# Expert FFN: weights chunked as 512 columns of gate or of up in turn, activation 512 wide

### Which function is being tuned?

```python
def expert_block(args):                  # 128 tokens of one expert
    x_i, e = args
    gu = x_i @ w_gate_up[e] + b_gate_up[e]        # (128,1024)@(1024,2048)
    gate, up = jnp.split(gu, 2, axis=-1)
    gate = jnp.minimum(gate, 7.0)
    up = jnp.clip(up, -7.0, 7.0)
    act = (up + 1.0) * (gate * jax.nn.sigmoid(1.702 * gate))
    return act @ w_down[e] + b_down[e]            # (128,1024)@(1024,1024)
# top 4 of 32 experts for each of 1024 tokens; weighted sum into y
x = x + gt2 * y
out = rmsnorm(x, final_g)
```

### What does the change do?

A chunk of weights is now 512 columns of gate (even chunks) or of up (odd chunks). A unit still has 24 products of 512 columns. Only the units of up yield an activation, 512 columns wide; it is turned by 4 transposes in the next unit, and a second product of 24 products (four steps of 128) follows at that unit's end. The order of the pieces of weights is a table by unit. Gate and up are loaded in 2 transfers of 1 MB a chunk. The last round is written apart and loads no weights for a further expert. The last stage's constants are loaded during the end of the experts' stage into the weights' buffers; the gate row and combine weights are stored in DRAM earlier and come back in the same way.

```diff
+def columns_of(c):
+    at = c % 2 * FF + c // 2 * HC          # HC = 512
+    return slice(at, at + HC)
 def load_gu(m, sp, e, c, b, half, done):
-    for g in range(2):
-        src = w[bass.ds(e, 1), :, k, g, c * FC:(c + 1) * FC].rearrange("a p k n -> p (a k) n")
-        sp.dma_start(m.gu_raw[:, b, k, g], src).then_inc(done, 16)
+    src = w[bass.ds(e, 1), :, k, columns_of(c)].rearrange("a p k n -> p (a k) n")
+    sp.dma_start(m.gu_raw[:, b, k], src).then_inc(done, 16)
...
+        PIECES = {False: [g_(0, 1, 2, 3), g_(0, 1, 2, 3) + d_(0, 1, 2, 3), g_(0, 1, 2, 3), g_(0, 1, 2, 3) + d_(4, 5, 6, 7)],
+                  True: [g_(0), g_(1, 2, 3) + d_(0, 1), g_(0) + d_(2, 3), g_(1, 2, 3), g_(0), g_(1, 2, 3) + d_(4, 5), g_(0) + d_(6, 7), g_(1, 2, 3)]}
...
-            def turn_a(n):
-                pe.wait_ge(activated, n + 2)
-                pe.wait_ge(a_lo_done, n + 1)
-                for k in range(KD):
+            def turn_a(w):
+                pe.wait_ge(activated, w + 2)
+                pe.wait_ge(a_lo_done, w + 1)
+                for k in range(HF):                # HF = 4
...
-                        if k == (TURN_A_K if l else 3):
-                            after_first(pe, r, l, lambda: turn_a(n - 1))
+                        if whole and k == TURN_A_K:        # whole = pc % 2 == 1
+                            after_first(pe, r, l, lambda: turn_a(w))
...
-                            for g in range(2):
-                                ins = pe.matmul(p_gu[:, l % 2, g], pick[:, g], m.bias_hl[:, c * FC:(c + 1) * FC], start=False, stop=False)
+                            ins = pe.matmul(p_gu[:, l % 2], pick[:, c % 2], m.bias_hl[:, c // 2 * HC:(c // 2 + 1) * HC], start=False, stop=False)
...
-                    after_first(pe, r, l, lambda: down(n - 1, q4 + (pc if l else -1), B + 2, pc, ps))
+                    if whole:
+                        if l:
+                            down(w, q8 + HF * (pc // 2), B + 2, ps, pc == 1, pc == CH - 1)
+                        else:
+                            after_first(pe, r, l, lambda: down(w, q8 - HF, 0, 0, False, True))
...
             def activate(n, w, s, parity, on_pe):
                 if on_pe:
+                    dve.wait_ge(hidden, n + 3)
+                    dve.tensor_scalar(gb[:, 1], p_gu[:, parity], 1.0 - LIMIT, 1.0 + LIMIT, ALU.max, ALU.min).then_inc(with_bias, 1)
...
+                dve.wait_ge(swished, w + 1)
+                dve.scalar_tensor_tensor(out=av[:], in0=sg[:, s], scalar=GATE_MAX, in1=gb[:, 1], op0=ALU.min, op1=ALU.mult).then_inc(activated, 1)
...
+            wait_apart(sp, gu_lo_done, 16 * n + 4)
+            sp.dma_start(m.c_bd, m.b_down[0]).then_inc(once_in, 16)
+            sp.dma_start(m.c_gf, m.final_g.rearrange("(a d) -> a d", a=1).to_broadcast([P, D])).then_inc(once_in, 16)
+            for t in range(2):
+                sp.dma_start(m.c_x2[:, t], m.x2[t * P:(t + 1) * P, :]).then_inc(once_in, 16)
+            sp.dma_start(m.c_gate, m.gate_row.to_broadcast([P, D])).then_inc(once_in, 16)
+            sp.dma_start(m.c_wcT.rearrange("p t n -> p (t n)"), m.wc_rows).then_inc(once_in, 16)
...
 # last stage
-            sp.dma_start(bd[:], m.b_down[0]).then_inc(once_in, 16)
-            sp.dma_start(gf[:], m.final_g.rearrange("(a d) -> a d", a=1).to_broadcast([P, D])).then_inc(once_in, 16)
```

More of the change, by code:

```diff
@@ L42 @@
 FC = FF // CH
+HC = 2 * FC
 FIRST_K = 6
@@ L1984, in _ @@
                 v.inc(dve.tensor_copy(m.table[:, :, j], row2[:, j]))
-            v.step(dve.tensor_copy(m.rounds[:], ptab[0:1, 4 * ROWS:4 * ROWS + 1]))
+            v.inc(dve.tensor_copy(m.rounds[:, 0:1], ptab[0:1, 4 * ROWS:4 * ROWS + 1]))
+            v.step(dve.tensor_scalar(m.rounds[:, 1:2], ptab[0:1, 4 * ROWS:4 * ROWS + 1], -1.0, None, ALU.add))
             keep_weights(dve, m, r, LAST, 0)
@@ L2036, in phase_experts @@
         x_lo = sb(ctx, "e_x_lo", [P, SLOTS, KT, P], F32R)
[L2037 to L2041, removed]
+        a_hi = sb(ctx, "e_a_hi", [P, HF, P], F32R)
+        a_lo = sb(ctx, "e_a_lo", [P, HF, P], F32R)
+        gb = sb(ctx, "e_gb", [P, 2, HC], F32)
+        sg = sb(ctx, "e_sg", [P, SLOTS, HC], F32)
+        av = sb(ctx, "e_act", [P, HC], F32)
         ys = sb(ctx, "e_y", [P, D], F32)
@@ L2104, in units, with half_of @@
                 yield l, c, s, s == 0, seq[l - 1]
+        def half_of(two, c, s):
+            return 2 * (c // 2) + 1 - s if two else c // 2
         def by_pe(two, c):
             return not two or c == 0
+        g_, d_ = (lambda *k: [("g", j) for j in k]), (lambda *k: [("d", f) for f in k])
+        PIECES = {False: [g_(0, 1, 2, 3), g_(0, 1, 2, 3) + d_(0, 1, 2, 3), g_(0, 1, 2, 3), g_(0, 1, 2, 3) + d_(4, 5, 6, 7)],
+                  True: [g_(0), g_(1, 2, 3) + d_(0, 1), g_(0) + d_(2, 3), g_(1, 2, 3), g_(0), g_(1, 2, 3) + d_(4, 5), g_(0) + d_(6, 7), g_(1, 2, 3)]}
         def after_first(eng, r, l, body):
@@ L2134, in _, with body @@
                 gu(0, 2, 0, half)
-            def body(r, U, two):
-                here, there = expert_of(sp, r), expert_of(sp, r + 1)
+            def body(r, U, two, final=False):
+                here = expert_of(sp, r)
+                there = None if final else expert_of(sp, r + 1)
                 q4 = sp.snap(4 * r)
@@ L2147, in body @@
                         wait_apart(sp, gu_lo_done, QG * q4 + QG * (c + 1) + (half + 1) * QG // 2)
-                        gu(here if c == 0 else there, (c + 3) % CH, (c + 1) % 2, half)
-                    wait_apart(sp, dn_lo_done, KD * q4 + KD * (c + 1))
-                    dn(here if c < 2 else there, (c + 2) % CH, c % 2)
+                        if c == 0 or not final:
+                            gu(here if c == 0 else there, (c + 3) % CH, (c + 1) % 2, half)
+                        else:
+                            sp.sem_inc(gu_in[(c + 1) % 2][half], 16)
+                    for f in ((c,) if two else ((), (0, 1), (), (2, 3))[c]):
+                        wait_apart(sp, dn_lo_done, KD * q4 + KD * (f + 1))
+                        if f < 2 or not final:
+                            dn(here if f < 2 else there, (f + 2) % CH, f % 2)
+                        else:
+                            sp.sem_inc(dn_in[f % 2], 16)
                 if not two:
@@ L2155, in body @@
                     sp.sem_inc(bias_in[1], 32)
-            total, n = rounds(sp, body)
+            n = sp.value_load(m.rounds[0:1, 0:1], min_val=1, max_val=MAX_ROUNDS)
+            end = sp.value_load(m.rounds[0:1, 1:2], min_val=0, max_val=MAX_ROUNDS)
+            with sp.Fori(0, end) as r:
+                U = sp.snap(entry(sp, r, 3, 4 * (MAX_ROUNDS * SLOTS)))
+                two = entry(sp, r, 2, 1)
+                with sp.If(two > 0):
+                    body(r, U, True)
+                with sp.Else():
+                    body(r, U, False)
+            U = sp.snap(entry(sp, end, 3, 4 * (MAX_ROUNDS * SLOTS)))
+            two = entry(sp, end, 2, 1)
+            with sp.If(two > 0):
+                body(end, U, True, True)
+            with sp.Else():
+                body(end, U, False, True)
+            wait_apart(sp, gu_lo_done, 16 * n + 4)
[5 more added lines that the diff above has]
+            sp.dma_start(m.c_wcT.rearrange("p t n -> p (t n)"), m.wc_rows).then_inc(once_in, 16)
+            wait_apart(sp, once_in, 96)
             for half in range(2):
-                wait_apart(sp, gu_in[0][half], 64 * n + 64)
-                wait_apart(sp, gu_in[1][half], 64 * n + 32)
+                wait_apart(sp, gu_in[0][half], 32 * n + 32)
+                wait_apart(sp, gu_in[1][half], 32 * n + 16)
             for b in range(2):
@@ L2235, in turn_x, with down @@
                 ins.then_inc(x_turned, 1)
-            def turn_a(n):
-                pe.wait_ge(activated, n + 2)
-                pe.wait_ge(a_lo_done, n + 1)
-                for k in range(KD):
+            def turn_a(w):
+                pe.wait_ge(activated, w + 2)
+                pe.wait_ge(a_lo_done, w + 1)
+                for k in range(HF):
                     ins = pe.transpose(p_at[:, k * P:(k + 1) * P], av[:, k * P:(k + 1) * P], m.ident[:])
                 ins.then_inc(a_turned, 1)
[L2245 to L2249, removed]
+            def down(w, pieces, blocks, s, first, last):
+                pe.wait_ge(a_lo_done, w + 2)
+                if first:
                     pe.wait_ge(y_out, blocks)
[L2251 to L2255, removed]
+                for f in range(HF):
+                    if first:
+                        pe.wait_ge(dn_lo_done, pieces + f + 1)
+                    elif f == 0:
+                        pe.wait_ge(dn_lo_done, pieces + HF)
+                    for half in range(2):
+                        cols = slice(half * N, (half + 1) * N)
+                        ins = three(pe, p_dn[:, s, cols], (a_hi[:, f], a_lo[:, f]), (dn_hi[:, f // KD, f % KD, cols], dn_lo[:, f // KD, f % KD, cols]),
+                                    first and f == 0, last and f == HF - 1)
```

(116 more changed lines are left out.)

89 lines of the change are left out of this document (47 added, 42 removed).

### What did one profiled run look like?

How to read it: one execution, slowest core, us unless ns; L and a number is a source line. 1 busy time by engine, 2 the same in 40 slices (tenths; PEclk the granted TensorE clock), 3 DMA queues, 4 the chain that set the end, 5 groups by cost and what they waited for, 6 DMA issues and landing times. The chain is left out here.

```text
span 2962.1 us, 42755 instructions
## 1 busy us (share of the span) xinstructions
PE 2679.7 (90%) x12623; PEld 2148.4 (73%) x12624; DVE 1852.9 (63%) x2747; ACT 1512.6 (51%) x2198; POOL 316.2 (11%) x376
## 2 busy tenths in 40 slices
PE   4999799987889489999999999999999999999993
PEld 4888677765668367787878778777887787778771
DVE  4332154535556588566676865887658868776855
ACT  5221144433432177455565755776457757565741
POOL 0000011110002211110111101111111111111100
PEclk7999899997899699999999999999999999999995
DMA  6652222112343379668686986898668969876966
GB/s 244 232 192 79 95 84 75 63 54 79 131 153 135 136 267 334 198 215 291 213 278 212 358 274 211 282 339 286 215 215 280 337 202 355 288 254 209 355 205 209
DMA packets 431080, 639.53 MB, mean 216 GB/s; under 512 B 28034, under 2 KB 346676, under 8 KB 430884
## 3 DMA queue, kind: packets, MB, share of 16 engines
q1 hardware_dynamic: 402080, 562.46, 55.7%
q0 software_dynamic: 27712, 71.96, 9.1%
q10 hardware_dynamic: 1220, 4.21, 0.3%
HBM read 594.31 MB, written 64.73 MB: 222 GB/s over the span
## 5 line engine op out<-in xcount | busy, mean ns | idle before, releaser
L2443 DVE TENSOR_TENSOR e_gu_lo<-gu_raw,e_gu_hi 128x1024 fp32r<-128x1024 f32 x564 | 681.1, 1221 | 160.5 <-ACT e_gu_hi L2315 159.4
L82 PE MATMUL e_pgu<-e_gu_hi,e_x_hi 128*128 128x512 f32 x1568 | 643.5, 410 | 7.7 <-DVE e_x_lo L2473 5.7
L84 PE MATMUL e_pgu<-e_gu_hi,e_x_lo 128*128 128x512 f32 x1568 | 616.8, 393 | 0.0
L83 PE MATMUL e_pgu<-e_gu_lo,e_x_hi 128*128 128x512 f32 x1568 | 614.4, 392 | 0.0
L2315 ACT ACTIVATE e_gu_hi<-gu_raw 128x1024 fp32r<-128x1024 f32 x564 | 581.5, 1057 | 64.0 <-DMA gu_raw<-in_w_gate_up_dram 31.3
L84 PEld LDWEIGHTS e_pgu<-e_gu_hi,e_x_lo 128*128 128x128 f32 x1568 | 295.1, 188 | 64.5
L2449 DVE TENSOR_TENSOR e_dn_lo<-dn_raw,e_dn_hi 128x1024 fp32r<-128x1024 f32 x280 | 333.4, 1220 | 9.7 <-ACT e_dn_hi L2321 9.7
L82 PEld LDWEIGHTS e_pgu<-e_gu_hi,e_x_hi 128*128 128x128 f32 x1568 | 296.6, 189 | 54.2 <-issue 8.5
L83 PEld LDWEIGHTS e_pgu<-e_gu_lo,e_x_hi 128*128 128x128 f32 x1568 | 296.9, 189 | 46.2
L82 PE MATMUL e_pdn<-e_dn_hi,e_a_hi 128*128 128x512 f32 x784 | 308.9, 394 | 22.7 <-DVE e_a_lo L2477 21.2
L84 PE MATMUL e_pdn<-e_dn_hi,e_a_lo 128*128 128x512 f32 x784 | 305.8, 390 | 0.0
(11 more groups left out here) (411 smaller groups left out, 4047.8 us busy)
## 6 DMA issues: line engine op xcount, KB each, us to landing
gu_raw<-in_w_gate_up_dram SPq DMA_DIRECT2D x572, 512.0 KB, 6.2
dn_raw<-in_w_down_dram SPq DMA_DIRECT2D x142, 1024.0 KB, 9.5
wada_later<-in_w_ada_dram SPq DMA_DIRECT2D x32, 512.0 KB, 3.9
gu_bias<-hidden_bias SPq DMA_DIRECT2D x42, 256.0 KB, 7.6
win_raw<-in_w_in_dram POOLq DMA_DIRECT2D x5, 2048.0 KB, 10.9
proj_by_token<-out_stage SPq DMA_DIRECT2D x32, 256.0 KB, 2.8
wg_raw<-in_w_in_dram POOLq DMA_DIRECT2D x16, 512.0 KB, 4.9
gates_transposed<-g_stage POOLq DMA_DIRECT2D x32, 256.0 KB, 2.3
```

The source lines that it names most:

```text
L82: pe.matmul(out, a[0], w[0], start=first, stop=False)
L83: pe.matmul(out, a[0], w[1], start=False, stop=False)
L84: return pe.matmul(out, a[1], w[0], start=False, stop=last)
L2443: dve.tensor_tensor(gu_lo[:, b, 2 * j:2 * j + 2], gu_raw[:, b, 2 * j:2 * j + 2].rearrange("p k g n -> p k (g n)"), gu_hi[:, b, 2 * j:2 * j ...
```

### What were the times without the change?

| | us |
|---|---|
| median of 3 runs | 2966.21 (2963.55 to 2967.75) |
| profiled execution | 2963.74, span 2962.1 |
| PE busy / PE weight loads | 2679.7 / 2148.4 |
| DVE (VectorE) / ACT (ScalarE) busy | 1852.9 / 1512.6 |
| split of gate/up weights: low (DVE) 564 pieces / high (ACT) | 1221 ns / 1057 ns each |
| a_hi on ACT, a_lo on DVE, 128x256, 196 each | 383 ns / 421 ns each |
| experts' first products: first and last start | 1048.9 to 2876.9 |
| in the last stage: load of final_norm_g / first four products | 4.26 / 3.79 |

### What did the forecast say?

TensorE, busy 94 to 100 of every 100 us in the experts' stage, was taken as the bound, leaving small gains: 2966 - 15 (bias) - 16 (waits) - 4 (last stage) + 1 (stores) = 2932 us, between 2902 and 2955.

### Faster or slower?

The edit cost 3.5% of the run time.

| | us |
|---|---|
| before, median of 4 runs | 2965.77 (2963.55 to 2967.75) |
| changed, median of 4 runs | 3069.81 (3063.36 to 3072.59) |
| ratio | 1.0348, 95% interval 1.0329 to 1.0367 |
| profiled execution, span / mean granted clock | before 2962.1 / 0.953, changed 3070.1 / 0.933 |

What follows compares the result with a forecast made beforehand.

Steps and rivals of the forecast that it cites:

- the shorter way to the turning of the activation: Experts' stage, rounds of one block: turning 15 products after the unit's end comes 0.5 us late, 42 times, costing 21 us.
- 45 us of waits: TensorE's waits in the experts' stage, for the activation (41.9 us) and its low part (19.1): 45 of 61 left, gain 16.
- The bias: Bias by TensorE in the experts' stage: one product of 512 columns instead of two of 256, 18 us, of which 15 counted.
- The last stage: Last stage no longer waits 4.26 us for its constants; first products run beside the load of the sums: about 4 us.
- The transfers eased as forecast: Weight loads in the experts' stage: rows twice as long should ease the 31.3 us for which ScalarE waited on them.
- The strongest way to the other side: VectorE's eight pieces and the short way delay TensorE 2 us at 98 turnings, 196 us at worst; about 2970 us; slower 0.07.

### Why was the prediction wrong?

- **The main cause: the end of a round of one block, where TensorE stood still 4.5 to 5.1 us and then ran at half its clock.** The prediction said that the shorter way to the turning of the activation would cost 21 us and that 45 us of waits would be left. The waits were looked for at the wrong product: its sum put the split of the next round's tokens at nothing, and gave no reason. At the activation they fell, from 41.9 to 32.2 us, and at its low part from 19.1 to 3.1 us: better than forecast. (The prediction's own terms do not give its 45: half of 61 us and the 21 us against it are 51.5.) But ScalarE and VectorE also split the next round's tokens, the weights' pieces stand in the same queues, and the change does two things there. It puts eight pieces, four of the next gate and four of down, 8 x 1.2 us on VectorE, ahead of or among that split in one unit of some 6 us, and it takes away the second product that stood between the last unit and the next round (12 products, 2.7 us). TensorE waited 105.0 us in 22 places for the tokens' low part and what VectorE does behind it, 21 of them at the ends of rounds of one block, where the kernel before had one such wait, 5.7 us at the stage's start. An estimate from these traces accounts for the outcome: 99 us of new waits and some 43 us of slower clock, less 26 us of waits at the activation and its low part, 5 us in the last stage and 1 us for the bias, are 110 us; measured were 104.
- **Neither order nor early turning alone cures it; together they do.** ScalarE's pieces stand behind the tokens in its program, and it stood 4.6 us before tokens that TensorE turned only behind the second product, now 24 products long, so the eight pieces started late. With the turning ahead of the second product and all eight pieces ahead of the last tokens, and nothing else changed, the kernel took 2948.07 us instead of 3069.81, 0.56% less than before the change. With the turning alone moved it took 3065.78 us, 4 us less and about the scatter of the runs, since ScalarE then stood 5.62 us three pieces later; with the pieces alone, 3081.30 us; with the split put ahead of four pieces, 3045.05 us, since the activation's low part then came late (48.9 us).
- **The clock, which the prediction left out.** The sum had no term for it. After one such wait, of 4.45 us up to 1682.1 us, the granted clock was 0.50 from 1682 to 1687 us, the level of 1.2 GHz. With 18 products put into each gap the clock of the stage was 1.00 instead of 0.96 and the kernel took 3032.25 us, so some 43 of the lost microseconds were the clock's. The Trainium skill, TensorE: Matmul & The Clock Gate, section HAM oscillation, says of a kernel whose products wait for a transfer in each turn of a loop that each turn starts on the slow clock. This trace, where the wait is for another engine, agrees, with 12 matrix instructions in the 5 us after the wait and 25 in the 5 us after those.
- **The bias, forecast at 15 us, was worth about 1.** The prediction took the 188 ns of a weight load for the distance between the two narrow products. In the timeline before, the two of them took 0.24 us, from 1716.63 to the next product at 1716.87:

```profile
1716.63 0.40 PE L2291 MATMUL e_pgu<-bias_hi_lo,picked_rows 128*128 128x256 f32 x2
1716.87 0.39 PE L82 MATMUL e_pgu<-e_gu_hi,e_x_hi 128*128 128x512 f32 x1
```

  The one wide product takes 0.23 us (1674.08 to 1674.31 in the changed kernel), so 112 of them save about 112 x 0.01 = 1 us. A duration in the list is not the pitch: the rows above last 0.39 and 0.40 us and start 0.24 us apart, and a weight load of 0.19 us runs beside the product before it. The Trainium skill, TensorE: Matmul & The Clock Gate, section Back-to-back issue gap, gives N / 2.4 + 2.5 ns for one product by itself, 109 ns at 256 columns; two of them, an estimate by that page of 0.22 us, come near the 0.24 us of this trace.
- **The last stage: right.** Its first sum starts 3.9 us after the stage's first load (3018.58 to 3022.49) where it took 8.7 us (2906.38 to 2915.03), a gain of 4.7 against the 4 forecast. Before, then changed:

```profile
2906.38 0.37 SPq L2569 DMA_DIRECT2D c_bd<-in_b_down_dram  x1
...
2915.03 1.22 DVE L2608 TENSOR_TENSOR c_acc<-c_y,ps 128x1024 f32<-128x1024 f32 x1 [30.67 <-PE ps L2586]
```

```profile
3018.58 0.81 SPq L2665 DMA_DIRECT2D c_y<-expert_sum  x2
...
3022.49 1.22 DVE L2697 TENSOR_TENSOR c_acc<-c_y,ps 128x1024 f32<-128x1024 f32 x1 [26.70 <-PE ps L2676]
```

  From the last first-product to the end it is 83.6 us instead of 84.5. That hides the gain, as 48 second products stand behind that point instead of 24, 5.4 us of work that used to stand ahead of it. For the same reason the store of the last rows but one comes 8.0 us after that product instead of 5.4 (2986.5 to 2994.54; 2877.6 to 2882.97): 12 products more, 2.7 us, stand between.
- **The transfers eased as forecast, and for nothing.** ScalarE waited 0.3 us for gate and up instead of 31.3, and the transfers' share of the stage fell from 0.82 to 0.73; no wait of TensorE for a piece of gate or up is listed in the kernel before, so these waits of ScalarE had not reached it.
- **The strongest way to the other side** named VectorE's eight pieces in a row, but made them late for the turnings of the activation, 2 us at each of 98, and put that at 2,970 us with a chance of 0.07 (by its own terms half of 196 us is 98 and not 80, and the end some 2,985). The pieces were the right suspect and the turnings the wrong victim: 21 places cost 4.7 us each, and the clock on top.

### What carries over to other kernels?

When work is made coarser, lay out the order of every engine for one turn of the loop and ask at each boundary what else stands in the same queue ahead of what TensorE needs next, and which product covers it; the sum of the work says nothing, as here VectorE, ScalarE and the transfers all had less to do and the kernel lost 104 us. The longest wait in the list need not be the one to remove: one wait of ScalarE, taken away alone, gave 4 us of 122, no more than the scatter, since the next wait in its queue stood three pieces behind it. And count a stop of some microseconds on TensorE with the slow clock that follows, here about 2 us for each 4.7.

### What did the runs show that was not expected?

- After a wait of 4.45 us at the end of a round of one block the granted clock of the changed kernel stayed at 0.50 from 1682 to 1687 us. In the kernel with the split ahead of the pieces of down, TensorE waited 2.19 us at the round's end with the clock at 1.00 after it, and 2.27 us for the activation's low part 8.7 us later with the clock at 0.60 after it; two gaps of about the same length had a different end. The windows after the two:

```profile
1664.00:1668.00 4.00, 3.94 (x18) 3.22 (x19) 3.90 (x7) 3.95 (x6) 0.20 (x1) 1.00 0.90 315
...
1673.00:1677.00 4.00, 4.00 (x12) 3.16 (x12) 4.00 (x4) 2.25 (x3) 0.00 (x0) 0.60 0.86 282
```

- A kernel can become 37.6 us faster by 378 useless products, 86 us of TensorE's time, where they fill gaps that are there anyway.
- Left open: the kernel with both moves beats the one before by 14.6 us, and the waits of TensorE do not give that: 25.3 us less at the activation and its low part (41.9 + 19.1 before, 32.6 + 3.1 now) stand against 30 us more at the rounds' ends. Part of it is the last stage: from the last first-product to the end that kernel takes 84.4 us with 48 second products in it, where the kernel before takes 84.5 with 24, so some 5 us are won there; the bias gives about 1. What makes up the rest (fewer switches to the turning, 98 instead of 196, among them) was not run by itself.
